# Routing of a mixture-of-experts layer in batches of 4, 3 and 1 token tiles, with the first gathers placed between the expert loads

**Trace summary.** One profiled execution on the slowest core, in us unless ns is written; L12 is line 12 of the kernel. 1 busy time (PEld: TensorE's weight loads), 2 busy tenths in 40 slices (PEclk: granted clock), 3 DMA queues, 4 the chain that ended last, 5 costly groups with the idle time before them and its releaser, 6 DMA issues.

```text
span 1173.4 us, 13622 instructions
## 1 busy us (share of the span) xinstructions
PE 1039.3 (89%) x4760; PEld 832.1 (71%) x4760; DVE 910.3 (78%) x858; ACT 668.2 (57%) x603; POOL 288.0 (25%) x223
## 2 busy tenths in 40 slices
PE   5899899789999799959999999999999999999700
PEld 2476676577887588857888888888888888888500
DVE  2774687788979635576988988988889889889568
ACT  5535778650213021325778778778777787787412
POOL 0030142123422000011432233233233222332173
PEclk9899998899999899958999999999999999999955
DMA  9521112123654433189899999999999999998273
GB/s 336 186 72 42 36 37 73 36 71 115 208 180 179 179 127 125 73 324 397 320 389 377 372 387 369 384 385 368 389 380 379 388 367 390 393 378 320 109 306 125
DMA packets 73867, 295.37 MB, mean 252 GB/s; under 512 B 12678, under 2 KB 47590, under 8 KB 61543
## 3 DMA queue, kind: packets, MB, share of 16 engines
q1 hardware_dynamic: 64328, 278.10, 62.7%
q0 software_dynamic: 9504, 16.80, 3.8%
HBM read 283.33 MB, written 29.36 MB: 266 GB/s over the span
## 4 chain that ended last, share of the span: by engine, by line
PE 78%; DVE 12%; ACT 4%; DMA 3%; issue 2%; POOL 1%; SPq 1%; POOLq 0%; DVEq 0%; ACTq 0%
PE main L751 12%; PE main L752 12%; PE main L753 12%; PE lat L751 10%; PE lat L753 10%; PE lat L752 10%; PE main L1000 2%; PE lat L862 2%; DVE fin_x L1995 2%; PE b L1030 1%; DVE fin_y L1984 1%; PE b L907 1%; DVE fin_y L1383 1%; DMA x_all<-in_x 1%; PE b L765 1%
## 5 line engine op out<-in xcount | busy, mean ns | idle before, releaser
L1672 DVE TENSOR_TENSOR w_lo<-raw,w_hi 128x2048 fp32r<-128x2048 f32 x192 | 428.8, 2288 | 56.0 <-ACT w_hi L1252 56.0
L1252 ACT ACTIVATE w_hi<-raw 128x2048 fp32r<-128x2048 f32 x192 | 356.9, 1912 | 11.2 <-PE lat L753 6.7
L751 PE MATMUL lat<-w_hi,xT_hi 128*128 128x512 f32 x512 | 207.3, 405 | 5.3 <-DVE xT_lo L1893 5.3
L753 PE MATMUL lat<-w_hi,xT_lo 128*128 128x512 f32 x512 | 201.3, 393 | 0.0
L752 PE MATMUL lat<-w_lo,xT_hi 128*128 128x512 f32 x512 | 200.9, 392 | 0.0
L751 PE MATMUL main<-h_hi,ws_hi 128*128 128x512 f32 x320 | 129.7, 405 | 4.5 <-POOL ws_lo L617 4.3
L753 PE MATMUL main<-h_hi,ws_lo 128*128 128x512 f32 x320 | 125.8, 393 | 0.0
L752 PE MATMUL main<-h_lo,ws_hi 128*128 128x512 f32 x320 | 125.7, 393 | 0.0
L751 PEld LDWEIGHTS lat<-w_hi,xT_hi 128*128 128x128 f32 x512 | 97.4, 190 | 32.5 <-DVE w_lo L1672 7.7
L753 PEld LDWEIGHTS lat<-w_hi,xT_lo 128*128 128x128 f32 x512 | 96.8, 189 | 21.2
L752 PEld LDWEIGHTS lat<-w_lo,xT_hi 128*128 128x128 f32 x512 | 97.2, 190 | 18.3
(11 more groups left out here) (287 smaller groups left out, 1677.2 us busy)
## 6 DMA issues: line engine op xcount, KB each, us to landing
raw<-in_exp_w_gate SPq DMA_DIRECT2D x32, 2048.0 KB, 10.6
raw<-in_exp_w_up SPq DMA_DIRECT2D x32, 2048.0 KB, 11.8
raw<-in_exp_w_down SPq DMA_DIRECT2D x32, 2048.0 KB, 11.3
piece<-in_ada_w SPq DMA_DIRECT2D x24, 1024.0 KB, 5.4
piece<-in_w_in SPq DMA_DIRECT2D x10, 1024.0 KB, 5.7
fin_y<-y_d SPq DMA_DIRECT2D x8, 1024.0 KB, 12.2
x_all<-in_x SPq DMA_DIRECT2D x2, 2048.0 KB, 9.8
piece<-in_w_out SPq DMA_DIRECT2D x4, 1024.0 KB, 6.0
```

The lines of the kernel that those rows point to most:

```text
L751: pe.matmul(out_ap, a[0], b[0], start=first, stop=False)
L753: return pe.matmul(out_ap, a[1], b[0], start=False, stop=last)
L1252: act.activation(w_hi[k][:], raw[c.slot][:, UNIT * hf:UNIT * hf + UNIT], ACT.Copy).then_inc(S["hi_done"], 1)
L1672: dve.tensor_tensor(w_lo[k][:], raw[c.slot][:, UNIT * hf:UNIT * hf + UNIT], w_hi[k][:], ALU.subtract)\
```

**Old kernel.**

| what | value |
|---|---|
| median of 3 runs | 1176.63 us (1175.49 to 1179.51) |
| profiled execution: its own time, its span | 1175.4 us, 1173.4 us |
| busy share of the span: PE, DVE, ACT, POOL | 89%, 78%, 57%, 25% |
| chain that ended last, by engine | PE 78%, DVE 12%, ACT 4%, DMA 3% |
| PE busy, 400 to 480 us (output projection) | 80.0 of 80 us, granted clock 1.00 |
| PE busy, 380 to 400 and 500 to 520 us | 12.05 and 12.38 of 20 us, granted clock 0.83 and 0.50 |
| PE busy, 600 to 1100 us (experts) | 500 of 500 us, granted clock 1.00, DMA share 0.95 |

**Task.**

```python
x = x + g1 * (concat([y_rnn, y_conv]) @ w_out)                 # 8 tiles of 128 tokens
m = rmsnorm(x, norm2_g) * (1 + sc2) + sh2                      # (1024, 1024)

g_logits = m @ router_group_w + router_group_b                 # 4 groups
p_group = softmax(g_logits); grp = argmax(g_logits); p_g = max(p_group)
e_logits = (m @ router_exp_w + router_exp_b).reshape(T, 4, 8)
e_in_grp = e_logits[arange(T), grp]                            # 8 experts of that group
top_p, top_local = top_k(softmax(e_in_grp), 2)
gates = p_g * top_p / sum(top_p)
top_e = grp * 8 + top_local
# tokens sorted by expert, each expert's block padded to 128:
y = (silu(xblk @ w_gate[e]) * (xblk @ w_up[e])) @ w_down[e]    # 32 experts, 1024 -> 512 -> 1024
x = x + g2 * sum_k(gates_k * y_k)
out = rmsnorm(x, final_norm_g)
```

**Modification.** The router's norm factors are brought onto the partitions by 16 small transposes on TensorE (`b7`, after the first projection tile) in place of a multiplication with the identity and a reduction on VectorE; the folding itself moves behind the first tile's residual. Routing runs in batches of 4, 3 and 1 tiles. The ranks and slots of the first batch are made during tile 6, those of the second within the last tile. ScalarE squares into `x_in` instead of `m_row`, and issues the last store of `m`. The expert loads start after the last tile; the load of chunk 3 and later ones wait until both first gathers have landed. The gates are computed from one exponential ratio in five operations. The gate table is built in two halves, the second behind the turning of the first expert's block. The overflow counts are computed after the first expert's step, and the overflow slots only within the conditional loop. The cut parts are the placement of the small buffers, the list of semaphores, lines in which `HALF` becomes the batch's size, and the unchanged arithmetic of the overflow sums.

```diff
@@ -42,7 +42,7 @@
 POOL_G2 = (3, 5)
 NONE = 4096
 NR = 8 + NE
-HALF = NT // 2
+BATCHES = ((0, 4), (4, 3), (7, 1))
 
 LAT = CTX + 3
 XC = LAT + SEQ
@@ -527,7 +527,7 @@
             sp.wait_ge(S["row_set"], N_ADA2)
             sp.dma_start(g2_d, rows[0:1, 3, :]).then_inc(S["g2_out"], 16)
             sp.wait_ge(S["g2_out"], 16)
-            for t in range(NT):
+            for t in range(NT - 1):
                 sp.wait_ge(S["x1_set"], t + 1)
                 sp.dma_start(x1_d[P * t:P * t + P, :], x1[t % 2][:]).then_inc(x1_out[t % 2], 16)
                 if t + 2 < NT:
@@ -538,8 +538,15 @@
             sp.wait_ge(S["main_done"], N_MAIN + NT)
             first = [("g", 0), ("u", 0), ("g", 1), ("u", 1), ("d", 0), ("g", 2)]
             for c in range(1, RAW):
+                if c == 2:
+                    sp.wait_ge(S["x1_set"], NT)
+                    sp.dma_start(x1_d[P * (NT - 1):P * NT, :], x1[(NT - 1) % 2][:]).then_inc(x1_out[(NT - 1) % 2], 16)
+                if c == 3:
+                    sp.wait_ge(gath[0], 16)
+                    sp.wait_ge(gath[1], 16)
                 if c == RAW - 1:
-                    sp.wait_ge(S["p2_set"], 1)
+                    sp.wait_ge(S["m_set"], NT)
+                    sp.wait_ge(S["rexp_in"], 1)
                 sp.dma_start(raw[c][:], exp_w[first[c][0]][first[c][1]]).then_inc(raw_in[c], 16)
             _, cs = plain(2)
             load_chunk(cs[1], "u", 2, True)
@@ -916,23 +923,26 @@
                                j == 0, j == KT - 1)
                 return mm
 
-            def ranks(t0, before):
-
-                o = main[:, 0, 0:NE * HALF].rearrange("p (t e) -> p t e", e=NE)
-                pe.matmul(o, tri[:], hot_s[:, t0:t0 + HALF, :], start=True, stop=False)
-                if before:
-                    pe.matmul(o, ones[:], tot[:].unsqueeze(1).to_broadcast([P, HALF, NE]), start=False, stop=False)
-                for i in range(HALF - 1):
-                    n = HALF - 1 - i
-                    mm = pe.matmul(o[:, i + 1:, :], ones[:], hot_s[:, t0 + i:t0 + i + 1, :].to_broadcast([P, n, NE]),
-                                   start=False, stop=(n == 1))
+            def ranks(b, bank):
+
+                t0, n = BATCHES[b]
+                o = bank[:, 64:64 + NE * n].rearrange("p (t e) -> p t e", e=NE)
+                pe.wait_ge(S["hot_set"], b + 1)
+                mm = pe.matmul(o, tri[:], hot_s[:, t0:t0 + n, :], start=True, stop=(n == 1 and not b))
+                if b:
+                    mm = pe.matmul(o, ones[:], tot[:].unsqueeze(1).to_broadcast([P, n, NE]), start=False, stop=(n == 1))
+                for i in range(n - 1):
+                    mm = pe.matmul(o[:, i + 1:, :], ones[:], hot_s[:, t0 + i:t0 + i + 1, :].to_broadcast([P, n - 1 - i, NE]),
+                                   start=False, stop=(i == n - 2))
                 mm.then_inc(S["cum_done"], 1)
 
-            def table(t0, first, last):
+            def table(b):
+                t0, n = BATCHES[b]
+                pe.wait_ge(S["slots_set"], b + 1)
                 for k in range(TOPK):
-                    for t in range(t0, t0 + HALF):
-                        mm = pe.matmul(main[:, 0, 512:512 + NE], slot_hot[:, k, t, :], blk_tok[:, k, t, :], start=(first and k == 0 and t == t0),
-                                       stop=(last and k == TOPK - 1 and t == t0 + HALF - 1))
+                    for t in range(t0, t0 + n):
+                        mm = pe.matmul(main[:, 0, 512:512 + NE], slot_hot[:, k, t, :], blk_tok[:, k, t, :], start=(k == 0 and t == 0),
+                                       stop=(k == TOPK - 1 and t == NT - 1))
                 return mm
 
             for t in range(NT - 1):
@@ -948,49 +958,62 @@
                         pe.wait_ge(S["x1_set"], t)
                         turn_x1(t - 1, 0)
                         turn_x1(t - 1, 1)
+                    if t == 6 and j == 5:
+                        ranks(0, b7)
                 mm.then_inc(S["main_done"], 1)
                 if t == 0:
                     pe.wait_ge(S["fold_set"], 1)
-                    pe.wait_ge(S["route_in"], 64)
+                    for w in range(2):
+                        for j in range(KT):
+                            mm = pe.transpose(b7[:, KT * w + j:KT * w + j + 1], rows[0:1, 1 + w, P * j:P * j + P], ident[0:1, 0:1])
+                    mm.then_inc(S["fold_turned"], 1)
+                elif t == 1:
+                    pe.wait_ge(S["fold_set"], 3)
                     pe.matmul(b7[:, 0:NR], ones[:], fold_s[:], start=True, stop=True).then_inc(S["cst_done"], 1)
-                    pe.wait_ge(S["fold_set"], 2)
-                else:
+                if t == 2:
+                    pe.wait_ge(S["cst_set"], 1)
+                if t == 6:
+                    pe.wait_ge(S["slots_set"], 1)
+                if t:
                     logits(t - 1, 0)
                     logits(t - 1, 1)
 
             t = NT - 1
             pe.wait_ge(free[t % 2], (N_MAIN + t) // 2)
-            out_product(t, 0, range(KT)).then_inc(S["half_done"], 1)
+            out_product(t, 0, range(4))
             pe.wait_ge(S["x1_set"], t)
             turn_x1(t - 1, 0)
             turn_x1(t - 1, 1)
-            pe.wait_ge(S["hot_set"], 1)
-            ranks(0, False)
-            out_product(t, 1, range(4))
+            out_product(t, 0, range(4, KT)).then_inc(S["half_done"], 1)
             logits(t - 1, 0)
             logits(t - 1, 1)
+            out_product(t, 1, range(3))
             pe.wait_ge(S["x1h_set"], 1)
             turn_x1(t, 0)
-            out_product(t, 1, range(4, KT)).then_inc(S["main_done"], 1)
+            out_product(t, 1, range(3, 7))
+            ranks(1, main[:, 0, 0:512])
+            out_product(t, 1, range(7, KT)).then_inc(S["main_done"], 1)
             logits(t, 0)
             pe.wait_ge(S["x1_set"], t + 1)
             turn_x1(t, 1)
             logits(t, 1)
 
-            pe.wait_ge(S["slots_set"], 1)
-            table(0, True, False)
-            pe.wait_ge(S["hot_set"], 2)
-            ranks(HALF, True)
-            pe.wait_ge(S["slots_set"], 2)
-            table(HALF, False, True).then_inc(S["tabs_done"], 1)
+            table(0)
+            table(1)
+            ranks(2, main[:, 0, 0:512])
+            table(2).then_inc(S["tabs_done"], 1)
+            pe.wait_ge(S["sums_set"], 1)
+            pe.matmul(main[:, 1, 512:512 + NE], ones[:], tot_all[:], start=True, stop=True).then_inc(S["cnt_done"], 1)
+
+            def gate_table(tiles):
+                for t in tiles:
+                    for k in range(TOPK):
+                        mm = pe.matmul(main[:, 1, 0:NE], slot_hot[:, k, t, :], blk_gate[:, k, t, :], start=(k == 0 and t == 0),
+                                       stop=(k == TOPK - 1 and t == NT - 1))
+                return mm
 
             pe.wait_ge(S["gblk_set"], 1)
-            for k in range(TOPK):
-                for t in range(NT):
-                    mm = pe.matmul(main[:, 1, 0:NE], slot_hot[:, k, t, :], blk_gate[:, k, t, :], start=(k == 0 and t == 0),
-                                   stop=(k == TOPK - 1 and t == NT - 1))
-            mm.then_inc(S["gtab_done"], 1)
-            pe.matmul(main[:, 1, 512:512 + NE], ones[:], tot_all[:], start=True, stop=True).then_inc(S["cnt_done"], 1)
+            gate_table(range(NT // 2))
 
             def turn_x(b, first):
                 pe.wait_ge(gath[b.par], 16 * b.half + 16)
@@ -1046,6 +1069,7 @@
 
             b, cs = plain(0)
             turn_x(b, True)
+            gate_table(range(NT // 2, NT)).then_inc(S["gtab_done"], 1)
             gate_up("g", b, cs[0], True)
             gate_up("u", b, cs[1], True)
             turn_x(after(b), False)
@@ -1260,19 +1284,20 @@
             mT_copy(t - 1, 0)
             mT_copy(t - 1, 1)
             act.wait_ge(S["x1h_set"], 1)
-            act.wait_ge(S["m_out1"], 16 * (t // 2))
-            act.activation(m_row[t % 2][:, 0:512], x1[t % 2][:, 0:512], ACT.Square, accum_out=ssq[:, t:t + 1]).then_inc(S["half_sq"], 1)
+            act.activation(x_in[t % 2][:, 0:512], x1[t % 2][:, 0:512], ACT.Square, accum_out=ssq[:, t:t + 1]).then_inc(S["half_sq"], 1)
             mT_copy(t, 0)
             act.wait_ge(S["x1_set"], t + 1)
-            own.did(act.activation(m_row[t % 2][:, 512:D], x1[t % 2][:, 512:D], ACT.Square, accum_out=ssq[:, t + 1:t + 2]))
-            mT_copy(t, 1)
+            own.did(act.activation(x_in[t % 2][:, 512:D], x1[t % 2][:, 512:D], ACT.Square, accum_out=ssq[:, t + 1:t + 2]))
             own.wait()
             act.wait_ge(S["half_eps"], 1)
             act.activation(std[:, t:t + 1], ssq[:, t + 1:t + 2], ACT.Sqrt, scale=1.0 / D, bias=std[:, t + 1:t + 2]).then_inc(S["std_set"], 1)
+            mT_copy(t, 1)
 
             _, cs = plain(0)
             act.wait_ge(S["main_done"], N_MAIN + NT)
             hi(cs[0], 0)
+            act.wait_ge(S["m_set"], NT)
```

(227 more changed lines are left out.)

81 lines of the change are left out of this document (23 added, 58 removed).

**Forecast.** TensorE was taken to bound the kernel before and behind the change, waiting for VectorE between. Terms of 7, 5.4 and 6 us sum to 18.4 us, less 2 for a late third gather, giving 1160 us, range 1153 to 1168.

**Outcome.** Change in run time: -0.3%.

The changed kernel took 1173.97 us (median of 12 runs, 1170.32 to 1175.87) against 1177.51 us (12 runs) before: ratio 0.997, 95% interval 0.996 to 0.9981. It is 3.5 us faster where the forecast's terms came to 16.4 us.

The account below looks back on a forecast made before the run.

Parts of the forecast that it names:

- What moves TensorE's start into the first expert moves the end as much: Premise: TensorE is busy all the time in the projection tiles and the expert loop, so the end moves with the start.
- The third gather may come a little late: Expert loop: the third expert's gather now waits for the sums behind the first step; 2 us taken off the gain.
- the way to a slower result: First experts: held loads and late third gather make TensorE wait, lowering its clock; at 22 us cost, 1180; slower 0.03.
- The folding of the router's norm factors: Behind the first tile: TensorE's 6.5 us wait and about 2 us of slow matmuls go, 1.5 us returns; term 7 us.
- The tail of the routing: Last tile's second half to slot table in id_tab: 17.9 us falls to 12.5 with one tile behind it; term 5.4 us.
- From the slot table (`id_tab`) to the first product: Slot table in id_tab to first expert matmul: 17.2 us falls to 11.3; term 6 us.
- The sum: The three terms before the first expert add to 18.4 us; 2 us is taken off for the third gather.

**Why the prediction was wrong.**

The forecast was 1160 us, range 1153 to 1168, a gain of 16.4 us; measured were 1173.97 us against 1177.51 before. **The main cause is the gather of the third expert's tokens, issued 25.6 us behind the first expert's first product, where it had been issued 1.1 us ahead of it.** TensorE waited 10.8 us for it in the profiled execution and ran the next block 1.5 us slower (the granted clock was 0.50 at the end of the wait and 0.61 from 550 to 555 us). With that gather alone moved ahead of the wait for the gate table, the same kernel took 1160.17 us, 13.8 us less. That this is the forecast time doesn't make the forecast's sum right: in the trace of that run the way to the first product was 14.4 us shorter than before, where 18.4 were forecast.

- **What moves TensorE's start into the first expert moves the end as much, since TensorE is busy all the time behind it.** This premise failed. The start came 16.0 us sooner (511.77 against 527.74), the last expert's output only 4.9 us (1103.35 against 1108.28), for TensorE was not busy all the time between them: it waited 10.8 us for the third gather.
- **The third gather may come a little late; 2 us were taken off.** This step failed: it took 11.0 us, 9.5 up to the third block and 1.5 in it. The risk was seen and named also as the way to a slower result, by waits in each of the first experts, where only the third expert's was long. But no working was given for the 2 us. The stations behind VectorE's overflow sums are the gate table's copy at the end of the sums (531.5 us), two GpSimd copies of 2.09 and 2.25 us, 1.2 us to the issue, and a landing of 13.4 us. Against TensorE's readiness at 540.0 that is 10.8 us late. Rows of the kernel before would have told a part of it: 2.3 us from the table copy through GpSimd's two copies to the issue (0.34, 0.18 and 1.75), and 11.0 us for the first gather to land. With the table copy 19.7 us behind the first product (531.5 against 511.77, both from the trace after) that makes 33.0 us, where the use comes after 28.2: 4.8 us late, more than the 2 allowed and less than half of the 10.8 measured.
- **The folding of the router's norm factors: 7 us forecast.** Held. From the row's addition to the turning of the first tile the kernel before took 15.84 us (385.76 to 401.60), the changed one 8.12 us (384.27 to 392.39), 7.7 us less. The wait of 6.5 us and the slow matmuls behind it are both gone.
- **The tail of the routing: 5.4 us forecast, 1.0 us measured.** This step failed too. From the turning of the first tile to the slot table in id_tab it took 108.93 us before (401.60 to 510.53) and 107.98 after (392.39 to 500.37). The single last tile did shorten what lies behind the last residual, from 17.87 us (492.66 to 510.53) to 14.16 (486.21 to 500.37), but the residual itself came 2.8 us later, behind the ranks and slots of the batch of three, for which 2 us had been allowed. And the table matmuls of the first two batches (28 in the trace), 5.96 us at about 0.21 us each, now stand between the logits of the last tile and its ranks; VectorE was idle for 3.09 us there, and the granted clock was 0.50 from 490 to 500 us. Before, the first batch's table ran beside VectorE's choices. The forecast had not put these matmuls on the path.
- **From the slot table (`id_tab`) to the first product: 17.2 to 11.3 us forecast, since half of the gate table and the overflow sums leave this stretch and the first gather no longer queues behind four weight loads.** Held: 11.40 us (500.37 to 511.77), 5.8 us less. That the held loads make the first gather quick was borne out: with them released again it landed in 11.7 us instead of 4.8, and with them released and the third gather moved ahead the kernel took 1166.76 us, 6.6 us more than with that gather moved ahead alone.
- **The sum.** Measured in the traces: 7.7 + 1.0 + 5.8 = 14.5 us won up to the first product, where 18.4 were forecast; then 9.5 us lost up to the third block's turning (39.02 us after, 29.50 before) and 1.5 us in the block behind it. That leaves 3.5 us. Of the 12.9 us missing from the forecast, 9.0 are the late gather's (11.0 instead of 2) and 4.4 the tail's; the other two terms were 0.7 us better and 0.2 us worse. The profiled spans differ by 5.2 us; 1.5 us of it that execution of the changed kernel was ahead before it came to the change. That the medians differ by 3.5 us as well is in part chance, since the profiled execution lies 3.65 us below the median of the changed kernel, and that of the kernel before 2.0 us below its own.

Why the gather lost so much is settled in part. Its issue is what counts: moved ahead, it cost nothing, even among four loads (11.2 us to land). With only the gate table's copy put ahead of the overflow sums the kernel took 1160.72 us; the copy came 3.6 us sooner, the issue 7.6 us sooner, and the landing took 8.4 us instead of 13.4.

GpSimd's two copies stretch the lateness: they took 0.17 to 0.20 us with small operations or none on VectorE, and 2.09 and 2.25 us beside the two subtractions `w_lo<-raw,w_hi` (4.48 us). Making the subtractions wait for them took 4.75 us off the kernel (1169.22 us) although it added a wait, and still left TensorE waiting 4.7 us for that gather. The Trainium skill, "SBUF — State Buffer", section "Who interferes with whom", says that a VectorE instruction with two inputs in SBUF contends with a GpSimd instruction that reads SBUF. The trace agrees: `raw` and `w_hi` both lie there, the copies read a column of a table there, and they took 2.09 and 2.25 us beside that subtraction.

The landing stays open: 13.4 us in the changed kernel, 12.86 us with the subtractions made to wait, 8.4 us with the table's copy ahead of the sums (loads held in all three), and 7.75 us with the loads not held (1174.16 us in all, as the first gather then was late). The gather's own instruction on GpSimd varied too, from 2.83 us in the changed kernel to 1.02 us with the loads not held. No run took apart what each load in the queue and that instruction add. Nor did a run take the 28 matmuls off the routing tail's path; their price is read from the trace alone.

**What to carry to other kernels.**

When a producer moves behind the start of the consumer's loop, walk its whole chain of followers to the landing of the last transfer, with the durations that these have beside the work that will then run, and compare it with the moment of use; here a 0.19 us copy had 19 us of followers (531.50 to 550.79). A transfer that doesn't need a value shouldn't stand in program order behind a wait for it: swapping two calls on GpSimd was worth 13.8 us. Keep small GpSimd copies on a critical chain away from long VectorE operations with two SBUF inputs; here two copies took 4.3 us beside them and under 0.4 us without.

**What the runs showed of the hardware.**

- GpSimd's copy of one column (128x1) took 0.17 to 0.20 us alone and 2.09 to 2.25 us beside VectorE's subtraction with two SBUF inputs (2.29 us for one). GpSimd's instruction for the third or the fourth expert's gather took 1.02 to 1.15 us where no such subtraction ran beside it and 2.00 to 3.05 us where one did.
- The first gather of 128 rows of 4 KB landed in 4.8 us in the changed kernel, where the expert loads were held, and in 11.0 us before and 11.7 us with the loads released. The third expert's gather landed in 13.4 us in the changed kernel (DMA share 1.02 meanwhile) and in 8.4 us with the table's copy ahead of the sums, with the DMA engines as busy; with the loads released it landed in 7.75 us (share 0.83).
- Putting the table copy 3.6 us sooner moved the kernel by 13.2 us, against 4.75 us for a gather issued 4.3 us sooner by the other edit; the landing fell from about 13 us to 8.4 only in the first case. Why is open.
